# A sum of squares computed in two column ranges, later value transposes, and a third buffer for the cached values

### What is the reference?

```python
proj = jnp.dot(h, p['w_in'])
q, k, v, u_a, v_a = jnp.split(proj, [W_B, 2 * W_B, 3 * W_B, 3 * W_B + W_A], axis=-1)
...
attn = moba_attention(q, k_all, v_all, pos0, p['rel_bias'])   # samples: 256 cached keys and values per sequence
u_a = jax.nn.gelu(u_a)
v_a = layer_norm(jax.nn.gelu(v_a), p['ln_sgu_g'], p['ln_sgu_b'])
gm = chunk_spatial_gate(u_a.reshape(groups), v_a.reshape(groups), p['w_s'], p['b_s']).reshape(n, t, W_A)
mixed = jnp.concatenate([rms_norm(gm, p['norm_a_g']), rms_norm(attn, p['norm_b_g'])], axis=-1)
x = layer_norm(ALPHA * x + gate1 * jnp.dot(mixed, p['w_out']), p['ln1_g'], p['ln1_b'])
...
def rms_norm(x, g):
    return x * lax.rsqrt(jnp.mean(x * x, axis=-1, keepdims=True) + LN_EPS) * g
```

### What was edited?

The sum of squares of the gate half ("sum a") is split: the 256 prompt columns are summed behind slab 77, the 32 sample columns ("sum ad") behind the last slab (79). Their roots have places of their own (RRa, RRd); the reciprocal and the product for the prompt columns move ahead, into steps 78 and 79 of VectorE's program, those for the samples follow behind the last slab. The transposes of the values (turn_v) move from between slabs 73 to 79 to behind the last slab, and all their copies go to ScalarE. The scores of head 1 move ahead of the first output slab. On VectorE, the logits of head 0 now come ahead of mix_lo of the first four tiles, and the low part of one output slab behind it. The cached values get a third buffer, and their loads wait for a use one sequence earlier.

```diff
--- before.py
+++ after.py
@@ -255,7 +255,8 @@
         rbias, _ = place("rbias", [BUCKETS + 1, HEADS], over=o_vn + 1568)
         bvec, _ = place("bvec", [HEADS, 2 * REL_N], over=o_vn + 1632)
         RRb, _ = place("RRb", [P, ROWS], over=o_vas)
-        RRa, _ = place("RRa", [P, ROWS], over=o_va + 6144 + 1536)
+        RRa, _ = place("RRa", [P, SEQ], over=o_hl + 17408)
+        RRd, _ = place("RRd", [P, SAMP], over=o_h + 4384)
         VA0, _ = place("VA0", [P, 1024], over=o_h)
         VA1, _ = place("VA1", [P, 1024], over=o_hl)
         Lp, _ = place("Lp", [P, 2 * 384], over=o_va)
@@ -274,6 +275,7 @@
         PN, _ = place("PN", [SAMP, 2 * P], over=o_h + 17408)
         KV0, _ = place("KV0", [P, 2048], over=o_hl + 9216)
         KV1, _ = place("KV1", [P, 2048], over=o_hl)
+        KV2, _ = place("KV2", [P, 2048], over=o_h + 9216)
         PTm, _ = place("PTm", [P, 2 * 512], over=o_ws)
         OS, _ = place("OS", [P, 2 * P], over=o_bd)
 
@@ -291,7 +293,7 @@
         ps = ctx.enter_context(nc.psum_tensor("ps", [P, 8, 512], F32))
         bias_rows = nc.dram_tensor("bias_rows", [2 * HEADS, REL_N], F32, kind="Internal").ap()
         ident = cst[:, C_ID:C_ID + P]
-        KV = (KV0, KV1)
+        KV = (KV0, KV1, KV2)
 
         def sem(name):
             return ctx.enter_context(nc.semaphore(name))
@@ -318,7 +320,7 @@
         var_ready, va_sd, va_rs, va_ready, gm_ready = sem("var_ready"), sem("va_sd"), sem("va_rs"), sem("va_ready"), sem("gm_ready")
         vas_done = sem("vas_done")
         logit_ready, exp_ready, prob_ready = sem("logit_ready"), sem("exp_ready"), sem("prob_ready")
-        kv_in, kv_used = [sem("kv_in0"), sem("kv_in1")], sem("kv_used")
+        kv_in, kv_used = [sem("kv_in0"), sem("kv_in1"), sem("kv_in2")], sem("kv_used")
         qm_ready, ptm_ready, pages_in, tails_stored = sem("qm_ready"), sem("ptm_ready"), sem("pages_in"), sem("tails_stored")
         s_logit, s_exp, s_prob = sem("s_logit"), sem("s_exp"), sem("s_prob")
         sq_ready, m_ready, mH_ready, m_split = (
@@ -418,6 +420,10 @@
 
             for t in range(4):
                 released(eng, ("in", LAST, 4 * p + t))
+
+        def root_at(a, lo):
+
+            return (RRd[:, :] if lo else RRa[:, :]) if a == 0 else RRb[:, lo:SEQ if lo == 0 else ROWS]
 
         block = ctx.enter_context(nc.Block())
 
@@ -584,23 +590,19 @@
                 if i == 72:
                     gates(0, 0, 5)
                     gates(0, 1, 7)
-                if i == 73:
-                    turn_v(0, 0, 6)
                 if i == 74:
                     gates(1, 0, 6)
                 if i == 75:
                     gates(1, 1, 5)
                 if i == 76:
                     decode_gates(7)
-                    turn_v(1, 0, 6)
                 if i == 77:
-                    turn_v(2, 0, 5)
-                    turn_v(0, 1, 6)
-                if i == 78:
-                    turn_v(1, 1, 7)
-
-            turn_v(2, 1, 6)
-            sum_squares("sum a", 5, 1, 32)
+                    sum_squares("sum a", 5, 1, 32, 0, SEQ)
+
+            turn_v(0, 0, 0)
+            turn_v(1, 0, 6)
+            turn_v(2, 0, 7)
+            sum_squares("sum ad", 5, 2, 32, SEQ, ROWS)
 
             def scores(h):
                 if h == 0:
@@ -658,25 +660,30 @@
 
             def past_values(n):
 
-                pe.wait_ge(kv_in[n % 2], 32 * (4 + n // 2 + 1))
+                buf = n % 3
+                pe.wait_ge(kv_in[buf], 32 * ((4, 4, 0)[buf] + n // 3 + 1))
                 pe.wait_ge(ptm_ready, n + 1)
                 for kt in range(2):
                     for h in range(HEADS):
                         hh, hq = divmod(h, 4)
                         o = (n % 2) * 512 + ((2 * hh + kt) * 4 + hq) * 32
                         mm = nc.tensor.matmul(ps[32 * hq:32 * hq + 32, hh, 0:P], PTm[:, o:o + 32],
-                                              KV[n % 2][:, kt * 1024 + h * P:kt * 1024 + (h + 1) * P],
+                                              KV[buf][:, kt * 1024 + h * P:kt * 1024 + (h + 1) * P],
                                               start=(n == 0 and kt == 0), stop=False)
                 mm.then_inc(kv_used, 1)
 
             scores(0)
+            scores(1)
+            turn_v(0, 1, 2)
+            turn_v(1, 1, 5)
+            turn_v(2, 1, 4)
             take(pe, "S past 0", 6)
             take(pe, "S past 1", 7)
             past_scores(0)
             new_scores()
             for h in range(1, HEADS):
-                scores(h)
                 if h >= 2:
+                    scores(h)
                     attend(h - 2)
                     past_scores(h - 1)
                 out_slab(h - 1)
...
@@ -958,7 +965,8 @@
             def copy_v(r, hg):
 
                 b = filled(act, ("v", r, hg))
-                release(nc.scalar.activation(Vrm[:, r * 1024 + hg * 512:r * 1024 + (hg + 1) * 512], b, ACT.Copy), ("v", r, hg))
+                dst = Vrm[:, r * 1024 + hg * 512:r * 1024 + (hg + 1) * 512] if r < 2 else Vn[0:SAMP, hg * 512:(hg + 1) * 512]
+                release(nc.scalar.activation(dst, b if r < 2 else b[0:SAMP, :], ACT.Copy), ("v", r, hg))
 
             def square_a(lo, hi_col, ready):
 
@@ -992,30 +1000,25 @@
                     scale_va(1)
                 if i == 72:
                     scale_va(2)
-                if i == 74:
-                    copy_v(0, 0)
                 if i == 76:
                     square_a(0, P, 1)
                 if i == 77:
-                    copy_v(1, 0)
-                if i == 78:
-                    copy_v(0, 1)
-                    square_a(P, 2 * P, 2)
+                    square_a(P, 2 * P, 2).then_inc(sq_ready, 1)
                 if i == 79:
-                    copy_v(1, 1)
                     square_a(SEQ, ROWS, 3).then_inc(sq_ready, 1)
+                    root(0, "sum a", 0, SEQ)
 
             def out_step(n):
                 hi_ahead(S_OUT, S_OUT // 4, n)
 
-            def root(a, job, lo=0, hi_col=ROWS):
+            def root(a, job, lo, hi_col):
 
                 b = filled(act, job)
-                release(nc.scalar.activation((RRa, RRb)[a][:, lo:hi_col], b[:, lo:hi_col], ACT.Sqrt, scale=1.0 / 1024, bias=eps_col(0)), job)
+                release(nc.scalar.activation(root_at(a, lo), b[:, lo:hi_col], ACT.Sqrt, scale=1.0 / 1024, bias=eps_col(0)), job)
 
             def mix_hi_at(k):
 
-                act.wait_ge(m_ready, k // 4 + 1)
+                act.wait_ge(m_ready, 1 if k < 8 else k // 4)
                 w = width(k)
                 nc.scalar.activation(mix_hi(k)[:, 0:w], mixed(k)[:, 0:w], ACT.Copy, scale=vec[:, V_NA + k:V_NA + k + 1]).then_inc(mH_ready, 1)
 
@@ -1043,10 +1046,16 @@
                 release(nc.scalar.activation(tile(proj, g, 0, SEQ), b[:, 0:SEQ], ACT.Copy), ("PV", g))
 
             def attention():
-                root(0, "sum a")
+                copy_v(0, 0)
+                copy_v(1, 0)
+                copy_v(2, 0)
+                root(0, "sum ad", SEQ, ROWS)
                 act.wait_ge(v_stored, 16)
                 for k in range(4):
                     mix_hi_at(k)
+                copy_v(0, 1)
+                copy_v(1, 1)
+                copy_v(2, 1)
                 exponentials(0)
                 for k in range(4, 8):
                     mix_hi_at(k)
...
@@ -1357,10 +1366,20 @@
                 released(dve, "gate decode")
                 dve.sem_inc(gm_ready, 1)
 
-            def copy_new_v(hg):
-
-                b = filled(dve, ("v", 2, hg))
-                release(nc.vector.tensor_copy(Vn[0:SAMP, hg * 512:(hg + 1) * 512], b[0:SAMP, :]), ("v", 2, hg))
+            def invert_root(a, job, lo_col):
+                released(dve, job)
+                rr = root_at(a, lo_col)
+                steps.link(nc.vector.reciprocal(rr, rr))
+
+            def norm_prompt(a, half):
+
+                m = tiles(proj, (24, 0)[a] + 4 * half, 4, 0, SEQ)
+                return vec_tt(m, m, spread(root_at(a, 0)[:, 0:1], [0, 4], [1, SEQ]), ALU.mult)
+
+            def norm_samples(a):
+
+                m = tiles(proj, (24, 0)[a], 8, SEQ, ROWS)
+                return vec_tt(m, m, spread(root_at(a, SEQ)[:, 0:1], [0, 8], [1, SAMP]), ALU.mult)
 
             def sgu_step(i):
                 if i == 48:
@@ -1398,7 +1417,10 @@
                 if i == 77:
                     gate_decode()
                 if i == 78:
-                    copy_new_v(0)
+                    invert_root(0, "sum a", 0)
+                if i == 79:
+                    norm_prompt(0, 0)
+                    norm_prompt(0, 1)
 
             for bank in range(5):
                 dve.sem_inc(bank_free[bank], 1)
@@ -1452,10 +1474,6 @@
                     nc.vector.tensor_copy(bvec[:, 0:REL_N], spread(b[0:HEADS, REL_N - 1:REL_N], [-1, REL_N]))
                     release(nc.vector.tensor_copy(bvec[:, REL_N:2 * REL_N], b[0:HEADS, 0:REL_N]), "bias")
                 sgu_step(i)
-            lo(S_OUT + AHEAD, AHEAD)
-            copy_new_v(1)
-
-
```

(47 more changed lines are left out.)

### What did one profiled run look like?

How to read it: one execution, slowest core, us unless ns; L and a number is a source line. 1 busy time by engine, 2 the same in 40 slices (tenths; PEclk the granted TensorE clock), 3 DMA queues, 4 the chain that set the end, 5 groups by cost and what they waited for, 6 DMA issues and landing times.

```text
span 1445.6 us, 29154 instructions
## 1 busy us (share of the span) xinstructions
PE 1379.4 (95%) x11350; PEld 1305.4 (90%) x11350; DVE 845.4 (58%) x1375; ACT 570.5 (39%) x828; POOL 109.6 (8%) x252
## 2 busy tenths in 40 slices
PE   6999999999898997999999999999999999999992
PEld 5998888898787886998999999999999999999992
DVE  2476546568665447555756554576665545657555
ACT  3523222353532337444444333444444333444333
POOL 1000000014111000001101000010010000101002
PEclk9999999999999999999999999999999999999996
DMA  9999988975676986877454554445445444454521
GB/s 378 379 325 384 351 329 306 339 270 182 226 267 222 349 319 234 310 287 262 141 179 148 182 164 160 162 151 181 160 156 178 161 160 160 163 170 146 197 88 66
DMA packets 89182, 324.86 MB, mean 225 GB/s; under 512 B 10573, under 2 KB 10573, under 8 KB 88720
## 3 DMA queue, kind: packets, MB, share of 16 engines
q1 hardware_dynamic: 81216, 294.69, 57.2%
q0 software_dynamic: 6880, 24.10, 4.8%
q10 hardware_dynamic: 1008, 4.98, 0.9%
HBM read 318.05 MB, written 5.67 MB: 224 GB/s over the span
## 4 chain that ended last, share of the span: by engine, by line
PE 92%; DVE 3%; ACT 2%; DMA 1%; issue 1%; SPq 0%; POOLq 0%; ACTq 0%; POOL 0%; DVEq 0%
PE ps L438 28%; PE ps L440 27%; PE ps L439 27%; PE ps L454 5%; ACT xT L1157 1%; DMA adaY<-w_ada 1%; PE ps L546 1%; PE ps L743 1%; DVE xT L1681 1%; DVE xT L1680 1%; ACT H L1171 1%; DVE wL L1267 1%; PE ps L620 0%; PE ps L667 0%; PE ps L753 0%
## 5 line engine op out<-in xcount | busy, mean ns | idle before, releaser
L1267 DVE TENSOR_TENSOR wL<-raw,wH 128x1024 fp32r<-128x1024 f32 x372 | 448.9, 1217 | 376.4 <-ACT wH L913 373.2
L913 ACT ACTIVATE wH<-raw 128x1024 fp32r<-128x1024 f32 x372 | 389.5, 1053 | 596.7 <-PE ps L440 572.5
L438 PE MATMUL ps<-hL,wH 128*128 128x288 f32 x2016 | 603.6, 299 | 7.0 <-DVE hL L1305 4.0
L440 PE MATMUL ps<-hH,wH 128*128 128x288 f32 x2016 | 600.2, 298 | 0.0
L439 PE MATMUL ps<-hH,wL 128*128 128x288 f32 x2016 | 599.0, 297 | 0.0
L438 PEld LDWEIGHTS ps<-hL,wH 128*128 128x128 f32 x2016 | 382.1, 190 | 20.3 <-issue 8.9
L439 PEld LDWEIGHTS ps<-hH,wL 128*128 128x128 f32 x2016 | 381.3, 189 | 0.5 <-issue 0.5
L440 PEld LDWEIGHTS ps<-hH,wH 128*128 128x128 f32 x2016 | 380.1, 189 | 0.0
L438 PE MATMUL ps<-ffL,wH 128*128 128x288 f32 x688 | 204.4, 297 | 0.0
L439 PE MATMUL ps<-ffH,wL 128*128 128x288 f32 x688 | 203.0, 295 | 0.0
L440 PE MATMUL ps<-ffH,wH 128*128 128x288 f32 x688 | 202.3, 294 | 0.0
(11 more groups left out here) (227 smaller groups left out, 982.3 us busy)
## 6 DMA issues: line engine op xcount, KB each, us to landing
raw<-w_up SPq DMA_DIRECT2D x168, 512.0 KB, 3.5
ada<-w_ada SPq DMA_DIRECT2D x112, 512.0 KB, 6.3
raw<-w_down SPq DMA_DIRECT2D x84, 512.0 KB, 3.5
raw<-w_in SPq DMA_DIRECT2D x80, 512.0 KB, 7.8
adaX<-w_ada SPq DMA_DIRECT2D x40, 512.0 KB, 5.4
adaY<-w_ada SPq DMA_DIRECT2D x40, 512.0 KB, 7.3
raw<-w_out SPq DMA_DIRECT2D x32, 512.0 KB, 4.9
KV<-keys POOLq DMA_DIRECT2D x16, 512.0 KB, 5.7
```

Of the source, the lines that this page charges most:

```text
L438: nc.tensor.matmul(out, wH[:, w:w + P], rhs_lo(kk), start=start, stop=False)
L440: mm = nc.tensor.matmul(out, wH[:, w:w + P], rhs_hi(kk), start=False, stop=stop)
L913: nc.scalar.activation(wH[:, o:o + cols], raw[:, o:o + cols], ACT.Copy).then_inc(hi_done, 1)
L1267: vec_tt(wL[:, o:o + cols], raw[:, o:o + cols], wH[:, o:o + cols].bitcast(F32), ALU.subtract).then_inc(split_done, 1)
```

### How long did it take before?

| what | before |
|---|---|
| time, median of 3 (lowest to highest) | 1449.84 us (1448.3 to 1453.35) |
| profiled execution: own time, span | 1447.23 us, 1445.6 us |
| busy share of TensorE, VectorE, ScalarE | 95%, 58%, 39% |
| TensorE without work, 358.2 to 365.3 us | granted clock 0.78 |
| next stretch, 365.3 to 372.3 us | granted clock 0.73 |
| around the last wait for cached values, 451.4 to 457.7 us | granted clock 0.74 |
| next stretch, 457.7 to 470 us | granted clock 0.86 |
| VectorE's release of the bank that the slab after the last cached values takes (L1533) | starts at 452.84 us, 0.47 us |

### Did it help?

The kernel now needs 0.6% less time.

The changed kernel takes 1442.17 us (median of 7, 1439.91 to 1445.08) against 1449.71 us: a ratio of 0.994, with a 95% interval from 0.993 to 0.995. It is faster by 7.5 us in the medians. The profiled execution took 1441.33 us.

A forecast was written before the change was run, and what follows sets the result against it. TensorE was taken to bound the kernel, standing still twice (7.1 and 3.4 us). Gains of 3.0 (first output slab), 4.2 (slab 14) and 0.8 us (clock) sum to 8 us: 1441.8 us, range 1437.5 to 1446.5.

The forecast's parts named there:

- The last cached values: TensorE's second wait, 3.4 us: three buffers, values asked for near 440.5 us; slab 14 starts at 453.5, not 457.7: 4.2 us gained.
- The clock behind that wait: Granted clock was low after the wait for the last cached values; the stretch behind it should recover about 1 us.
- The first output slab: End of TensorE's first wait, for normalised gate tiles: start at about 362.3 us instead of 365.3, 3.0 us gained.
- The clock behind the first wait: Low granted clock after TensorE's wait for the first gate tiles: little recovered, as some 3 us of wait remain.
- the first gain: At the first output slab, 3.0 us: prompt columns summed behind slab 77, so their root is ready near 351 us.
- TensorE's extra 1.2 us: Two sums for one on TensorE: 1.2 us more work, said to fall into what is left of the first wait.
- 3.0 + 4.2 + 0.8: Forecast gains: first output slab 3.0 us, slab 14 behind the last cached values 4.2, recovered clock 0.8; 8 us together.

### Why was the prediction right, and where its reason was not?

The forecast was 1441.8 us, a gain of 8 us; the kernel takes 1442.17 us, a gain of 7.5 us. The main cause of the gain is the third buffer for the cached values: alone in the kernel before, it takes 5.1 us off (3.3 to 6.7), while the rest of the change without it takes off 0.8 us (ratio 0.9991, 0.9982 to 1.0001). The second cause is the order of VectorE's program ahead of the first output slab, 1.7 us alone. These two together, without the split sum and the moved transposes, give a ratio of 0.9943 (0.9929 to 0.9956) where the whole change gives 0.994 (0.993 to 0.995).

- **The last cached values, forecast to be timely at a landing of 5.4 us, so that the output slab behind them (slab 14) starts 4.2 us earlier, bounded next by the bank that VectorE releases.** The start and the bound came as forecast. The wait of 3.4 us falls to 0.2, slab 14 is then held for 0.2 us by its bank, and it starts 6.05 us earlier, of which 1.8 us were won at the first output slab. The landing did not: the second page of the last load is issued at 441.10 instead of 449.38 us, but takes 8.6 us to land and not 5.4, so that TensorE still waits for it, for 0.19 us. That the longer landing cost next to nothing is luck; with the third buffer added alone to the kernel before it took 6.3 us, and no wait for values was left. The Trainium skill, Perfetto Trace Analysis, section Optimization Strategy, says that the same gap repeating on the engine that should be saturated can mean too little memory for the next tile, number of buffers included. In this trace the gap came only twice, 0.8 and 3.4 us, and the third buffer brought the two down from 4.2 us to 0.2.
- **The clock behind that wait, forecast as about 1 us.** Right in kind, too small: TensorE stood for 3.4 us, and 14 of the 24 matmuls of slab 14 started 0.24 us apart, where now only the first does. That is 1.6 us. Another 1.2 us of faster matmuls stand ahead of the slab, inside the 4.2 us.
- **The first output slab, forecast at 362.3 us, 3.0 us earlier.** It starts at 362.77 us, 2.6 us earlier. The sum lacked a hold of 1.1 us on VectorE: the first of the four splits of gate tiles took 1.60 us (all four 2.89 us, where 1.80 us are usual), because GpSimd's addition of 32x1024 ran from 358.73 to 361.10 us. With that addition moved ahead by 17 us the four took 1.80 us and TensorE's wait fell from 3.42 to 2.33 us. The kernel before paid the same hold on the same path, at a mask ahead of the reciprocal (1.33 us, where 0.21 us are usual).
- **The clock behind the first wait, forecast as little.** The wrong size, and the sign was against the change: 22 of the slab's 24 matmuls went at half clock instead of 15, although TensorE had stood for 3.4 us instead of 7.1. The granted clock was 0.50 for as long in both kernels, from 362.3 to 369.0 us before and from 361.4 to 368.1 us in the changed one; but before, 3.0 us of that fell into the wait, and in the changed kernel 1.4 us. Why it fell 0.9 us earlier is not shown. This gave back 0.75 us, so that slab 1 starts 1.8 us earlier and not 2.6. With the wait filled by matmuls that nobody reads, the granted clock stayed at 1.00 and the slab ended 1.9 us earlier.
- **The reason given for the first gain: the root is ready early because the sum is split.** This step failed. The split sum ends at 345.9 us, 9.6 us before a whole one, but the lead is spent before it matters. On ScalarE the square root stands in the program behind the rounding of a weight slab, which runs only from 349.2 us, so the root is ready at 350.9 us, as forecast, and 5 us before that of a whole sum (356.0 us). VectorE, in the order of its program, stands idle for it for 3.8 us. Then its reciprocal (1.75 us) holds the last evictions, and behind them come a low part, both prompt products (2.35 us for two), the queries, and the sample columns' own root and product, so the logits of head 0 start at 358.65 us. With the sum left whole and only VectorE's order changed (reciprocal and first product ahead of the logits, sample masks behind the first splits), the logits started at 359.6 us and the slab at 362.62 us. So the order does what the split was credited with; the split without the new order was not run.
- **TensorE's extra 1.2 us and the moved transposes fall into the wait.** Right: TensorE had work until about 359.3 us instead of 358.2, and still waited 3.4 us.

The errors nearly cancelled: up to slab 16 of the output projection the traces show 2.6 - 0.75 + 4.2 + 1.6 = 7.6 us, against 3.0 + 4.2 + 0.8. That this is also close to the 7.5 us of the medians is in part chance: over their whole spans the two profiled executions differ by 5.9 us, and the lost 1.7 us lie behind the stretch that the change touches.

A gain at the first output slab is not carried through whole. In the changed kernel without its third buffer output slab 1 starts 1.7 us earlier, but slab 16 only 0.9 us: TensorE waited 2.7 instead of 2.0 us for a bank ahead of slab 12, and the last load took 0.2 us longer to land. With the wait ahead of slab 0 filled, the same longer wait for a bank left 1.0 of 1.9 us.

What stays open: whether the split and the transposes have a gain or a loss of their own. The two ratios (0.9943 and 0.994) have intervals of about 2 and 1.5 us either way, so that about 2 us would not show.

### What carries over to other kernels?

When a chain ends on an engine with a fixed program order, look first at what stands ahead of the chain's instructions in that program: moving masks and logits by a few lines did here what splitting a sum across two stages was meant to do. Price a wait of TensorE as the wait plus the matmuls at half clock behind it (here 3.4 us of wait, and 2.8 us of slower matmuls: 1.2 us in the 48 small ones and 1.6 us in the slab behind them), and ask what comes next when it is gone (here a bank's release, 3.2 us behind the slab). A buffer that lets a transfer start one use earlier was worth about 5 us here, where TensorE stood for single loads; leave room for a landing that is longer than the one in the old trace (8.6 instead of 5.4 us).

### What did the runs show of the hardware that was not expected?

**A VectorE instruction with two inputs in SBUF was held by GpSimd's addition.** While GpSimd's addition of 32x1024 (2.37 us, both inputs in SBUF) ran, one VectorE instruction with two inputs in SBUF ended only behind it, whichever it was: the mask of 128x64 took 1.33 us in the kernel before and 0.21 us in the changed one, the first split 1.60 us in the changed kernel and about 0.5 us with the addition elsewhere, and the low part of 128x1024 took 2.20 us instead of 1.22 beside the moved addition. With VectorE's order changed alone, a product of 128x1152 that started 0.4 us before the addition's end took 1.65 us instead of 1.35. In the changed kernel, instructions with one input from PSUM (the logits, 0.28 and 0.41 us) or with a single input (the maxima, 0.29 and 0.41 us) kept their times beside it. The Trainium skill, SBUF — State Buffer, section Who interferes with whom, says that a VectorE instruction with two SBUF inputs contends with a GpSimd instruction that reads SBUF, and that the order of issue decides which of them is blocked; the runs agree, in all four places: the addition had started first each time. The mask in the kernel before (beside the addition), then in the changed kernel (without it):

```profile
357.51 1.33 DVE L1544 TENSOR_TENSOR SBi<-E,cst 128x64 f32<-128x64 f32 x1
```

```profile
363.78 0.21 DVE L1557 TENSOR_TENSOR SBi<-E,cst 128x64 f32<-128x64 f32 x1
```

**The time lost to the clock does not follow the length of the wait.** A wait of 7.15 us was followed by 15 matmuls at half clock, one of 3.42 us by 22, one of 2.33 us by 11; waits of 2.04 us for a bank were followed by 1 in some slabs and by 14 or 15 in others. The granted clock in such stretches was 0.50 (1.2 GHz). The Trainium skill, TensorE: Matmul & The Clock Gate, section What's actually happening, gives these two levels, 1.2 and 2.4 GHz, set by how busy the engine was; the trace agrees, with 0.50 behind the wait and 1.00 where the wait was filled. One such slab more or less is 1.5 us, which may be a part of why executions of one kernel differ by 1 to 2 us; no run here tests it.

**The same matmuls took one of two times at a granted clock of 1.00.** A stretch of 1536 matmuls of the feed-forward part, which no edit here touches and in which TensorE never waits (890.65 to 1095.41 us in the kernel before), took 204.76 us in five of the eight profiled executions and 206.45 to 206.47 us in three: the changed kernel, the one with the order alone, and the one with order and buffer. The slower pace is even over the stretch, 134.4 against 133.3 ns from start to start. Its cause is open, and it is another 1.7 us by which single executions can differ.
